# Neighbourhood attention over 256 latent keys per query tile, with other PSUM banks for scores and transposes

### What does this kernel compute?

```python
def neighbourhood_attention(q, k, v, k_c, v_c, rpb):
    # q, k, v: the latent tokens; k_c, v_c: the context; rpb (heads, 15, 31)
    rows = seq // GRID_W                       # 8
    kh = min(NA_WIN_H, rows)                   # 8
    cs = np.clip(qcol - NA_WIN_W // 2, 0, GRID_W - NA_WIN_W)
    col_ok = (kcol >= cs) & (kcol < cs + NA_WIN_W)
    # for a query: all rows, the columns of col_ok, all context keys
    # bias for latent keys: rpb[head, key_row - row + 7, key_col - col + 15]
    s = q @ k_cat.T * HEAD_DIM ** -0.5 + bias
    p = softmax(where(mask, s, -1e30))
    return p @ v_cat
# context tokens: o_c = attend(q_c, k_c, v_c), with no latent keys
```

### What was edited?

Latent tokens are now kept in blocks of 8 columns: inside the layer, token order is (column block, row, column in block). The shift of the layer norm writes this order, and the store of the attention output writes rows again. A query tile is then 16 columns by 8 rows, and all its windows lie in 32 columns, so it is scored against 256 latent keys. Two of the four windows start in the middle of a 128-token tile of value rows; for them a copy of the value rows shifted by 64 tokens is made with four transfers from SBUF to SBUF. The bias table is laid out by the host in the new order (768 columns per head, three kinds of window, not 1024), loaded in long rows, and masked by GpSimd as before; the clearing of its edges is gone. Latent tiles go in the order 0, 3, 1, 2. Where all pairs of a stage have at most 512 keys ("packed": this stage and the dilated one), the scores of one head fill one bank, two banks by turns for even and odd pairs, and each head half has its own bank for transposes.

```diff
+RUN = 8
+WINDOW = 32
+WINDOW_KEYS = WINDOW * ROWS
+WINDOW_STARTS = (0, 8, 24, 32)
+WINDOW_KINDS = (0, 1, 1, 2)
...
+def by_rows(x):
+    return x.rearrange("p (r b c) -> p r b c", r=ROWS, c=RUN)
+def by_columns(x):
+    return x.rearrange("p (b r c) -> p r b c", r=ROWS, c=RUN)
...
 class Norm:
...
-                    nc.scalar.activation(h, h, ACT.Identity, bias=self.shift(i, c)).then_inc(self.exact_ready.sem, 1)
+                    out = by_columns(self.latent[:, c, :]) if self.by_columns and i == 0 else h
+                    nc.scalar.activation(out, by_rows(h) if self.by_columns and i == 0 else h, ACT.Identity, bias=self.shift(i, c)).then_inc(self.exact_ready.sem, 1)
...
-            nc.scalar.activation(self.high[:, c, 0:self.width], self.h[:, c, 0:self.width], ACT.Copy).then_inc(k.x_high.sem, 1)
+            for t0, n in self.parts():
+                ins = nc.scalar.activation(self.high[:, c, t0:t0 + n], self.normed(c, t0, n), ACT.Copy)
+            ins.then_inc(k.x_high.sem, 1)
...
 def stage_attention(...):
...
-    bank = lambda half, part, m: k.psum[:, 2 * half + part, 0:m]
+    packed = all(pair.n_keys <= BANK for pair in pairs)
+    def bank(w, half, part):
+        m = pairs[w].counts[part]
+        if not packed:
+            return k.psum[:, 2 * half + part, 0:m]
+        first = sum(pairs[w].counts[0:part])
+        return k.psum[:, 2 * (w % 2) + half, first:first + m]
...
-    turned_tiles = k.psum[:, 4:6, :].rearrange("p b n -> p (b n)")
+    def turned_tiles(half):
+        return k.psum[:, 4 + half, :] if packed else k.psum[:, 4:6, :].rearrange("p b n -> p (b n)")
...
         @block.sync
         def _(sp):
+            if shifted:
+                shifted.load(sp, 0)
+            if table:
+                table.load(sp, 1)
+            if shifted:
+                shifted.load(sp, 1)
             if table:
                 table.load_others(sp)
...
-            if table:
-                table.clear(pool, table.GROUPS[1][0], NA_HEADS)
...
             def score(w):
-                if w:
+                if packed and w >= 2:
+                    pe.wait_ge(reduced.sem, reduced.at(2 * (w - 1)))
+                if not packed and w:
                     pe.wait_ge(reduced.sem, reduced.at(2 * w))
...
             def turn(w, half):
-                if w or half:
+                if packed and w:
+                    pe.wait_ge(copied.sem, copied.at(2 * w + half - 1))
+                if not packed and (w or half):
                     pe.wait_ge(copied.sem, copied.at(2 * w + half))
...
             def multiply(w):
                 pe.wait_ge(copied.sem, copied.at(2 * w + 2))
+                if pair.shift is not None:
+                    shifted.wait(pe, pair.shift)
...
+                        if packed:
+                            dve.wait_ge(scored.sem, scored.at(2 * w + half + 1))
...
 class NaTable:
     def mask(self, pool, h):
-        self.nc.gpsimd.tensor_tensor(self.tab[:, h, :, :], window, self.tab[:, h, :, :], ALU.subtract).then_inc(self.masked, 1)
+        blocks = lambda x: x.rearrange("p (b r c) -> p b r c", r=ROWS, c=RUN)
+        window = self.k.const("window").rearrange("p (b c) -> p b c", c=RUN).unsqueeze(2).to_broadcast([P, 3 * WINDOW // RUN, ROWS, RUN])
+        self.nc.gpsimd.tensor_tensor(blocks(self.tab[:, h, :]), window, blocks(self.tab[:, h, :]), ALU.subtract).then_inc(self.masked, 1)
...
+class ShiftedRows:
+    def load(self, sp, n):
+        columns = slice(n * BANK, (n + 1) * BANK)
+        for half, source in ((0, 1), (1, 0)):
+            to, of = (slice(x * HEAD, (x + 1) * HEAD) for x in (half, source))
+            sp.dma_start(self.rows[to, :, columns], self.v[of, half:half + TILES - 1, columns]).then_inc(self.shifted[n].sem, 16)
...
+    def key_tile(self, i, j):
+        start = WINDOW_STARTS[i] * ROWS + j * P
+        return self.v[:, start // P, :] if start % P == 0 else self.rows[:, start // P, :]
...
 def na_layer(k, t, layer, ahead):
...
+    order = (0, 3, 1, 2, 4, 5)
-        for i in range(ALL_TILES):
+        for i in order:
...
-                stores = [(b.q[:, g, 0:SEQ], k.psum[:, 6, :])]
+                stores = [(by_rows(b.q[:, g, 0:SEQ]), by_columns(k.psum[:, 6, :]))]
...
-            pairs.append(Pair([b.q[h, g, rows] for h in HALVES], [([(b.key[h, g, 0:SEQ], SEQ)] if latent else []) + [x] for h, x in zip(HALVES, context)],
+                first = WINDOW_STARTS[i] * ROWS
+                keys = [[(b.key[h, g, first:first + WINDOW_KEYS], WINDOW_KEYS), x] for h, x in zip(HALVES, context)]
...
-                    then_after=3 * ALL_TILES)
+                    then_after=4 * ALL_TILES, shifted=shifted)
```

More of the change, by code:

```diff
@@ L62 @@
 )
[L63 removed]
+CONST_SIZES = dict(ident=P, tri=P, ones=P, iota=P, heads=HEAD, window=3 * WINDOW, swap=P, causal=P, iota16=TOPK, band=3 * P, eps=1)
 def offsets(sizes):
@@ L509, in chunk_exact @@
                     norm.wait_exact(pe, i, c)
-                    mm = nc.tensor.matmul(bank, weights[:, c, :], norm.h[:, c, t0:t0 + n], start=(c == 0), stop=(c == k_chunks - 1))
+                    mm = nc.tensor.matmul(bank, weights[:, c, :], norm.normed(c, t0, n), start=(c == 0), stop=(c == k_chunks - 1))
                 mm.then_inc(k.product_done.sem, 1)
@@ L649, in newton, with __init__ @@
     k.dve(dve, nc.vector.scalar_tensor_tensor(y, t, 1.5, y, ALU.add, ALU.mult))
+def by_rows(x):
+    return x.rearrange("p (r b c) -> p r b c", r=ROWS, c=RUN)
+def by_columns(x):
+    return x.rearrange("p (b r c) -> p r b c", r=ROWS, c=RUN)
 class Norm:
-    def __init__(self, k, pieces, gain, shift=None, first=None, loads=None, v_context=None, split=None):
+    def __init__(self, k, pieces, gain, shift=None, first=None, loads=None, v_context=None, split=None, by_columns=False):
         self.k, self.nc, self.pieces, self.gain, self.shift, self.first = k, k.nc, pieces, gain, shift, first
-        self.loads, self.v_context = loads, v_context
+        self.loads, self.v_context, self.by_columns = loads, v_context, by_columns
         self.high, self.low = split or (k.h_high, k.h_low)
@@ L664, in __init__ @@
         self.h = k.place(f"norm_h{k.names}", BIG, KD, TOK)
-        self.v, self.y, self.u = (k.place(f"norm_{x}{k.names}", BIG + (KD + i) * TOK, TOK) for i, x in enumerate("vyu"))
+        self.v, self.y, self.u = (k.place(f"norm_{x}{k.names}", PICKS_AT if by_columns and x == "u" else BIG + (KD + i) * TOK, TOK) for i, x in enumerate("vyu"))
+        self.latent = k.place(f"norm_latent{k.names}", BIG + (KD + 2) * TOK, KD, SEQ) if by_columns else self.h
         self.sq_ready, self.sum_ready, self.v_ready, self.y_ready, self.h_ready = (
@@ L754, in vector @@
             dve.wait_ge(k.x_high.sem, k.x_high.at(c + 1))
-            nc.vector.tensor_tensor(self.low[:, c, 0:w], self.h[:, c, 0:w], self.high[:, c, 0:w].bitcast(F32), ALU.subtract).then_inc(k.x_low.sem, 1)
+            for t0, n in self.parts():
+                ins = nc.vector.tensor_tensor(self.low[:, c, t0:t0 + n], self.normed(c, t0, n), self.high[:, c, t0:t0 + n].bitcast(F32), ALU.subtract)
+            ins.then_inc(k.x_low.sem, 1)
     def count(self):
@@ L1537, in __init__, with stage_attention @@
         self.tiles = self.n_keys // P
-def stage_attention(k, name, pairs, scores_at, turned_at, stat_at, then, then_at, sink=None, table=None, then_after=0):
+def stage_attention(k, name, pairs, scores_at, turned_at, stat_at, then, then_at, sink=None, table=None, then_after=0, shifted=None):
     nc = k.nc
@@ L1594, in score @@
                     for half in range(2):
-                        mm = nc.tensor.matmul(bank(half, part, m), pairs[w].q[half], pairs[w].keys[half][part][0], start=True, stop=True)
+                        mm = nc.tensor.matmul(bank(w, half, part), pairs[w].q[half], pairs[w].keys[half][part][0], start=True, stop=True)
                         mm.then_inc((scored if part == 0 else scored_context).sem, 1)
@@ L1657, in _ @@
                         dve.wait_ge(scored_context.sem, scored_context.at(contexts))
+                        if packed:
+                            dve.wait_ge(scored.sem, scored.at(2 * w + half + 1))
                         lo, m = pair.counts
-                        nc.vector.tensor_scalar(sc[buf(w, half)][:, lo:lo + m], bank(half, 1, m), 1.0, first[half], ALU.mult, ALU.min,
+                        nc.vector.tensor_scalar(sc[buf(w, half)][:, lo:lo + m], bank(w, half, 1), 1.0, first[half], ALU.mult, ALU.min,
                                                 accum_out=least(w, half)).then_inc(V.sem, 1)
@@ L1666, in _ @@
                 for half in range(2):
-                    dve.wait_ge(scored.sem, scored.at(2 * w + half + 1))
+                    if not (packed and two):
+                        dve.wait_ge(scored.sem, scored.at(2 * w + half + 1))
                     if two:
@@ L1672, in _ @@
                     if pair.bias is None:
```

(106 more changed lines are left out.)

16 lines of the change are left out of this document (8 added, 8 removed).

### What did one profiled run look like?

The page is one execution under the profiler, slowest core; times in us unless marked ns, Lnnn a source line. Parts: engine busy times, 40 slices in busy tenths (PEclk is TensorE's granted clock), DMA queues, the critical chain, the costliest instruction groups (busy, mean ns, idle before and its releaser), DMA issues. The chain is left out here.

```text
span 3398.5 us, 51546 instructions
## 1 busy us (share of the span) xinstructions
PE 3245.2 (95%) x18667; PEld 2817.4 (83%) x18667; DVE 2274.4 (67%) x4666; ACT 1339.8 (39%) x2016; POOL 1352.5 (40%) x739
## 2 busy tenths in 40 slices
PE   8988999999999999999899999999989999999999
PEld 6756799999999999999686667788878877668877
DVE  7753888989995888887785777655460067654440
ACT  3444133335554433333313774422231145743331
POOL 3014356666665422221230664222223322444433
PEclk9989999999999999999999999999999999999999
DMA  7502457778999999998455504122212141133322
GB/s 240 147 26 106 167 162 253 238 242 306 370 354 359 391 371 361 361 364 291 137 170 131 95 2 161 63 62 62 62 46 68 46 132 57 70 105 93 94 79 93
DMA packets 235080, 588.98 MB, mean 173 GB/s; under 512 B 52580, under 2 KB 113508, under 8 KB 230797
## 3 DMA queue, kind: packets, MB, share of 16 engines
q1 hardware_dynamic: 177644, 420.58, 37.9%
q0 software_dynamic: 36864, 134.23, 10.6%
q10 hardware_dynamic: 20384, 31.73, 2.6%
HBM read 529.03 MB, written 56.91 MB: 172 GB/s over the span
## 5 line engine op out<-in xcount | busy, mean ns | idle before, releaser
L445 POOL TENSOR_TENSOR ahead_low<-w_raw,ahead_high 128x1024 fp32r<-128x1024 f32 (+1 forms) x159 | 421.3, 2650 | 872.8 <-ACT ahead_high L381 872.7
L241 PE MATMUL psum<-h_high,ahead_high 128*128 128x512 f32 (+1 forms) x1384 | 493.3, 356 | 4.7 <-POOL ahead_low L445 4.7
L242 PE MATMUL psum<-h_low,ahead_high 128*128 128x512 f32 (+1 forms) x1384 | 490.3, 354 | 0.0
L243 PE MATMUL psum<-h_high,ahead_low 128*128 128x512 f32 (+1 forms) x1384 | 488.9, 353 | 0.0
L381 ACT ACTIVATE ahead_high<-w_raw 128x1024 fp32r<-128x1024 f32 (+1 forms) x159 | 178.0, 1120 | 739.1 <-PE psum L243 701.8
L2179 POOL TENSOR_TENSOR pick_u_low<-pick_u_raw,pick_u_high 128x1024 fp32r<-128x1024 f32 x128 | 306.9, 2398 | 210.0 <-ACT pick_u_high L2302 208.9
L241 PE MATMUL psum<-peer_h_high,pick_u_high 128*128 128x384 f32 x1024 | 353.0, 345 | 9.0 <-POOL pick_u_low L2179 9.0
L242 PE MATMUL psum<-peer_h_low,pick_u_high 128*128 128x384 f32 x1024 | 346.9, 339 | 0.0
L243 PE MATMUL psum<-peer_h_high,pick_u_low 128*128 128x384 f32 x1024 | 344.0, 336 | 0.0
L241 PEld LDWEIGHTS psum<-h_high,ahead_high 128*128 128x128 f32 x1384 | 259.8, 188 | 47.0 <-issue 5.0
L243 PEld LDWEIGHTS psum<-h_high,ahead_low 128*128 128x128 f32 x1384 | 260.9, 188 | 40.4
(11 more groups left out here) (439 smaller groups left out, 8170.4 us busy)
## 6 DMA issues: line engine op xcount, KB each, us to landing
pick_u_raw<-in_expert_uT SPq DMA_DIRECT2D x128, 512.0 KB
v_raw<-in_expert_v SPq DMA_DIRECT2D x128, 512.0 KB
mod_w<-in_w_mod SPq DMA_DIRECT2D x88, 512.0 KB, 3.8
w_raw<-in_ffn_up SPq DMA_DIRECT2D x84, 512.0 KB, 3.6
gelu_dram<-pick_gelu ACTq DMA_DIRECT2D x128, 192.0 KB
gates_dram<-gate_plane SPq DMA_DIRECT2D x24, 1024.0 KB
g<-gates_dram SPq DMA_DIRECT2D x31, 768.0 KB
w_raw<-in_ffn_down SPq DMA_DIRECT2D x29, 704.0 KB, 4.1
```

The costliest lines, as they stand in the source:

```text
L241: nc.tensor.matmul(bank, w_high, x_high, start=first, stop=False)
L242: nc.tensor.matmul(bank, w_high, x_low, start=False, stop=False)
L243: return nc.tensor.matmul(bank, w_low, x_high, start=False, stop=last)
L445: nc.gpsimd.tensor_tensor(w_low[r % 2][:, :, :], raw[r % n_raw][:, :, :], w_high[r % 2][:, :, :].bitcast(F32), ALU.subtract).then_inc(k.w_ ...
```

### How fast was the old version?

| what | us |
|---|---|
| median of 3 runs (3395.29 to 3402.13) | 3401.39 |
| span of the profiled execution | 3398.5 |
| neighbourhood attention stage, from about 1867 to 2060 | 193 |
| TensorE busy in it (42.60 + 45.75 + 45.75 + 44.32) | 178.42 |
| ScalarE busy in it (34.69 + 36.55 + 37.15 + 38.57) | 146.96 |
| VectorE busy in it (36.51 + 36.39 + 35.94 + 30.54) | 139.38 |
| GpSimd busy in it (30.60 + 31.51 + 30.61 + 31.75) | 124.47 |
| dilated attention stage, from about 222 to 272 | 50 |

### Did it help?

New time over old: 0.9854, so faster.

The changed kernel took 3347.62 us (median of 4 runs, 3342.66 to 3351.6), the kernel before 3398.34 us (4 runs, 3391.91 to 3402.13) beside it on the same chip: 50.7 us less. The ratio is 0.9854, with a 95% interval of 0.9838 to 0.987.

The account below looks back on a forecast made before the run. TensorE paces the first latent layer's attention stage, then a loop through the other engines does. Savings of 36 and 2 us, losses of 1.5 and 1.5: 3401 minus 35, about 3366 us, range 3351 to 3381.

Parts of the forecast that it names:

- TensorE sets the pace of the stage before: First latent layer's attention stage, about 193 us: TensorE is busy 178 us, ScalarE 147, VectorE 139, GpSimd 125.
- TensorE's work falls by 53 us: Same attention stage: transposes 69 to 49 us, value products 59 to 42, score products 33 to 16, leaving about 125.
- ScalarE's part: Same stage: exponential 716 ns and copy 595 ns at 512 columns, 64 of each saving 28 us, leaving about 119.
- The loop then takes over at 3.2 to 3.3 us per pair, 157 us: Same stage: exponential, reciprocal, GpSimd's normalisation, transpose and copy, with table masking, limit 48 pairs; 36 us saved.
- The dilated stage saves 2 us: Dilated attention stage: it also gets the new banks, 2 us saved.
- The layer norm loses 1.5 us: First layer norm: rounding in two pieces per chunk and writing in column blocks, 1.5 us lost.
- The opening loses 1.5 us to shifted rows and table: Opening of the attention stage: shifted value rows and table come over the same queues, 1.5 us lost.
- The way to the other side: Attention stage: late shifted copies and table, slow GpSimd mask delaying upper-half normalisation; near 3412 us, chance 0.03 slower.

### Why was the forecast right in direction and too small?

**The main cause.** The change saved 50.7 us (3398.34 to 3347.62 us). By the two profiled executions it saved 55.3 us, 47.2 of them in the neighbourhood attention stage, which went from 192.3 to 145.1 us, and 6.0 in the dilated attention stage. Scoring 256 latent keys, not 512, with the old PSUM banks put back gave 148.9 us there: 43.4 us come from the fewer keys and the layout that goes with them. They come because the cut shortens every engine's work at once. With only TensorE's work cut in the kernel before, the stage fell to 180.3 us; with only the widths of VectorE, ScalarE and GpSimd cut, to 184.7 us. The new banks gave the other 3.8 us, and 5 to 6 us in the dilated stage, by one trace of each kernel.

**How far off the forecast was.** It started from 3401 us and took off 35, with a range of 20 to 50 us saved. The kernel before measured 3398 us this time, so 3 of the 18 us by which 3366 was too high are its own scatter; the saving itself was 50.7 us by the medians and 55.3 by the two profiled executions, just past the end of the range.

**TensorE sets the pace of the stage before: half right.** It was busy for 178 of 193 us, and with the other engines' widths cut and its own work kept the stage fell by only 7.6 us. But with its work cut to that of the changed kernel and the other engines kept, 34 us of its busy time went and the stage fell by only 12.0 us (its mean granted clock there was 0.97, not 1.00, as an estimate 5 us). The loop through exponential, reciprocal, scaling, transposes and copy stood right behind it. A busy share of 92% named the nearest limit, not the distance to the next one.

**TensorE's work falls by 53 us: 41 measured** (178.42 to 137.37 us). The forecast scaled each group by its number of instructions. The timeline shows bursts with a fixed part: 2, 4 and 6 transposes take 0.44, 0.66 and 0.88 us, which is 0.11 us each and 0.22 us a burst. So the transposes fell from 69.0 to 56.3 us, not to 49, and the value products from 59.4 to 48.1 us, not to 42; the score products lost 18.5 us, where 16 to 17 were forecast. ScalarE's part was right: 717 and 593 ns forecast as 716 and 595, and its busy time fell from 147.0 to 119.0 us as forecast.

**The loop then takes over at 3.2 to 3.3 us per pair, 157 us: this step failed.** The stage came to 145.1 us, 3.02 per pair. With half of the latent value products left out it took 140.1 us, so that loop takes at most 2.92 us per pair, not 3.2 to 3.3; with GpSimd's scaling cut from 512 to 256 columns it took 140.6 us, TensorE 96% busy, so TensorE's own queue allows about the same. After the change neither limit is above some 140 us, and the stage takes 5 us more than either; part of these, as an estimate 1 to 2 us, is TensorE's clock, which was 0.69 and 0.74 in two stretches of 3 us after the opening of the changed kernel and 1.00 throughout in the two kernels with less work. The forecast put this length on the loop, "with the table masking between", without rows that add up to it. It gave the stage 36 us of saving, and 47.2 were measured: that is 11 of the 18 us by which the forecast was too high. It also had TensorE give way to another engine, while TensorE, at 94% busy, stayed one of two limits.

**The dilated stage saves 2 us: 6.0 in the two profiled executions.** It took 45.6, 46.5 and 46.2 us in the three traces with a transposes bank per head half, and 49.7 to 51.6 in the five without, one of which had the score banks by turns (50.3 us). The size was off. As far as the traces show, the whole difference is TensorE's clock (last section), for which the sum had no term: TensorE's busy time fell by 5.9 us at a mean granted clock of 0.92, not 0.80, and its idle time stayed near 6.5 us.

**The layer norm loses 1.5 us: the work came, the time hardly.** Rounding took ScalarE 613 and 400 ns for each of 8 chunks where it had taken 828, 1.5 us in all. From the norm's first product with the gain to the first copy of the query product it was 29.8 us, not 29.1. Writing in blocks of 8 columns cost nothing: the step that adds the norm's shift took 722 ns for 512 columns in both kernels.

**The opening loses 1.5 us to shifted rows and table: it lost nothing to them.** No wait in the stage is for a transfer, and the first value product starts 9.2 us after the opening, not 12.3. The table now came in long rows: together with the shifted rows, 7.08 MB in 2672 packets had landed 25 us after the opening, where 6.88 MB in 27328 packets had taken some 38 us; the rate was near 400 GB/s once the shifted rows had come, and near 200 before the change. The Trainium skill, in "DMA: Bandwidth & Descriptors", section Specifications, puts the least size for full rate at 512 bytes and says that below it the transfer does a read-modify-write; the trace agrees as far as size goes, with packets of 256 bytes before and 2 to 3 KB after, and can't show the mechanism. The gain is off the path: in the stage no engine waited for the table in either kernel, and GpSimd's waits for its first part (8.9 us before, 18.9 after) had ended over 70 us ahead of it.

**The way to the other side did not come.** The mask in runs of eight elements took 1919 ns for 768 columns, where 1024 had taken 2353: 18% less for 25% fewer columns, so runs of eight cost little, and no wait for the shifted copies or the table came.

### What carries over to other kernels?

Before pricing a cut, ask what it does to each of the loops that are close to the limit: here TensorE's saving alone was worth 12 us, the others' 7.6, and both 43. A loop's length is better bounded from above by what the trace already runs at than summed from operations with margins: a margin is an error unless a row pays for it. In a pipeline of short matmul bursts count a fixed part for each burst. Of spare PSUM banks, try a separate one for each head half's transposes: here a second set of score banks showed no gain without it (150.9 us against 148.9 in the stage). Before taking a difference of a few microseconds for a change's, look at the granted clock of both stretches.

### What did the runs show of the hardware that was not expected?

**A short VectorE operation ended with GpSimd's.** In the kernel before, one of VectorE's scalings of 256 columns, 0.35 us at their shortest, took 1.71 us beside a table mask, and one in the kernel after 1.13 us. The two timelines (start, us, engine, what):

```profile
1958.71 2.35 POOL L2588 TENSOR_TENSOR na_tab<-consts,na_tab 128x1024 f32<-128x1024 f32 x1
...
1959.50 1.71 DVE L1638 TENSOR_SCALAR na_scores<-na_scores,na_stat 128x256 f32<-128x256 f32 x1
```

```profile
1930.75 1.81 POOL L2630 TENSOR_TENSOR na_tab<-consts,na_tab 128x768 f32<-128x768 f32 x1
...
1931.58 1.13 DVE L1683 TENSOR_SCALAR na_scores<-na_scores,na_stat 128x256 f32<-128x256 f32 x1
```

In both, VectorE's ends 0.15 us after GpSimd's (1961.21 after 1961.06, 1932.71 after 1932.56). The Trainium skill, in "SBUF — State Buffer", section Who interferes with whom, says that VectorE and GpSimd share a port pair as an exclusive lock, and that when VectorE works in a mode that uses both its pairs, the engine that comes second waits for the other's whole instruction; the trace agrees.

How often the two meet depends on the timing of the pipeline. With 256 latent keys and the old banks VectorE's scaling of 512 columns took 790 ns in the mean. It took 489 ns with score banks by turns, with one transposes bank or two, and 733 ns when GpSimd's scaling was cut to 256 columns. So it was the score banks that moved the two engines apart. That took 11 us off VectorE's busy time (113.2 to 102.1), and with one transposes bank the stage was no shorter for it, 150.9 us against 148.9.

**The dilated stage's gain is a higher clock of TensorE.** In that stage the granted clock opens at 0.50 (1.2 GHz) and rises to 1.00 (2.4 GHz). The kernel before, then after, in stretches of 10 us and as a whole:

```profile
222.00:232.00 10.00, 8.49 (x27) 3.45 (x28) 5.59 (x25) 4.69 (x17) 2.77 (x3) 0.50 0.32 105
232.00:242.00 10.00, 10.00 (x60) 6.36 (x62) 4.12 (x20) 5.61 (x19) 2.63 (x3) 0.60 0.00 1
242.00:252.00 10.00, 8.99 (x74) 5.03 (x72) 5.72 (x27) 8.19 (x25) 3.98 (x5) 1.00 0.01 2
...
222.00:274.00 52.00, 45.34 (x296) 26.11 (x298) 25.14 (x112) 34.95 (x103) 22.48 (x20) 0.80 0.06 21
```

```profile
225.00:235.00 10.00, 9.45 (x46) 4.20 (x42) 6.72 (x31) 6.72 (x23) 3.10 (x4) 0.62 0.31 105
235.00:245.00 10.00, 9.41 (x80) 5.47 (x78) 5.81 (x26) 7.94 (x25) 4.08 (x4) 1.00 0.01 2
...
225.00:271.00 46.00, 39.48 (x302) 22.12 (x298) 24.77 (x112) 34.09 (x104) 22.58 (x20) 0.92 0.07 24
```

Before, TensorE had run at the lower level for about 17 us of the stage when it rose, after for about 7.5. In both it had been busy without a gap just before. Near the end of the stage the clock of the kernel before fell once more (0.68 and 0.50 in its last two stretches of 2 us), that of the kernel after did not. TensorE's busy time is 5.9 us shorter after (45.34 to 39.48 us), and the rest of the stretch, in which it is idle, is as long as it was (6.7 and 6.5 us). Its 4.7 us of waits for ScalarE's copy are gone, but 5.8 us of waits for GpSimd came in their place.

The other traces say the same. With a transposes bank per head half the mean granted clock of the stage was 0.90 to 0.92 and the stage 45.6 to 46.5 us; without, 0.80 to 0.84 and 49.7 to 51.6 us; TensorE's idle time was 6.2 to 7.1 us in all eight. The shortest of those without, by 1.9 us, was one with the old banks in which the clock happened to rise some 10 us after the opening:

```profile
223.00:274.00 51.00, 43.77 (x304) 25.01 (x304) 24.88 (x112) 35.19 (x104) 22.54 (x20) 0.83 0.06 22
```

Why the rise comes sooner with the separate banks, in each of three traces (6 to 7.5 us after the opening, not 10 to 17), is not shown.
